# A second DMA queue, issued by ScalarE, for every other weight tile of a streaming encoder block on eight cores

### What does this kernel compute?

```python
def rms_norm(x, gain):
    return x * lax.rsqrt(jnp.mean(x * x, axis=-1, keepdims=True) + EPS) * gain

# SEQ = 512, D_MODEL = 2048, D_FF = 5632, DEPTH = 1, all float32
for l in range(DEPTH):
    h = rms_norm(h_res, norm_mix[l])
    proj = h @ w_in[l]
    u, v = proj[..., :SSM_WIDTH], proj[..., SSM_WIDTH:]
    y_ssm = s5_mixer(u, ...)        # diagonal state-space scan, then a GLU
    y_pool = pool_mixer(v, ...)     # trailing windows of 2, 4, 8, 16
    h_res = h_res + jnp.concatenate([y_ssm, y_pool], axis=-1) @ w_out[l]
    h = rms_norm(h_res, norm_ffn[l])
    ff = jax.nn.silu(h @ w_gate[l]) * (h @ w_up[l])
    h_res = h_res + ff @ w_down[l]
return rms_norm(h_res, norm_final)
```

### What was edited?

From tile 57 on the odd tiles (57, 59, ... 171: 58 of them) are no longer issued by SyncE but by ScalarE, on its own DMA queue. ScalarE issues them in groups behind its copy `F` of a block: four behind that of block 0, six behind each of blocks 1 to 9, none behind block 10. The waits, slots and transfers are otherwise those of before. With the numbering above, the copy of block i (i over 0) comes after tile 45 + 12i and the group behind it is tiles 53 + 12i, 55 + 12i, ... 63 + 12i.

```diff
+
+BESIDE = range(57, TILES, 2)
 GFIN_AT = 53
 MIXED = [8, 9]
 
@@ -536,7 +538,8 @@
             load(39)
             load(40)
             for n in range(41, TILES):
-                load(n)
+                if n not in BESIDE:
+                    load(n)
                 if n == GFIN_AT:
                     sp.wait_ge(s_rdy, 2 * ROUNDS)
                     for h in range(2):
@@ -699,6 +702,12 @@
                         wait_tile(act, AT["down", r - 2, 3])
                     nc.scalar.copy(F[r % 2][:, :, :].rearrange("p n t -> p (n t)"), ps[:, 6 + r % 2, 0:4 * OWN]) \
                         .then_inc(F_rdy, 1)
+
+
+            def load_beside(n):
+                slot = RAW_SLOT[n]
+                wait_tile(act, RAW_BEFORE[n])
+                act.dma_start(raw[slot][:, :], weights[weight_tiles(n)]).then_inc(raw_full[slot], 16)
 
 
             act.wait_ge(scratch_rdy, 1)
@@ -791,6 +800,8 @@
             for i in range(FB):
                 small_act("silu", i)
                 small_act("F", i)
+                for n in BESIDE[6 * i - 2 if i else 0:6 * i + 4]:
+                    load_beside(n)
             table_set(ACT.Sqrt)
```

### What does the profiler show before the change?

How to read it: one execution, slowest core, us unless ns; L and a number is a source line. 1 busy time by engine, 2 the same in 40 slices (tenths; PEclk the granted TensorE clock), 3 DMA queues, 4 the chain that set the end, 5 groups by cost and what they waited for, 6 DMA issues and landing times.

```text
span 629.8 us, 8642 instructions; the slowest of 8 cores (619.5 to 629.8 us)
## 1 busy us (share of the span) xinstructions
PE 469.7 (75%) x3298; PEld 280.1 (44%) x3298; DVE 191.8 (30%) x515; ACT 91.9 (15%) x154; POOL 3.9 (1%) x8
## 2 busy tenths in 40 slices
PE   6899999989878489999666566576666566666564
PEld 2676776767635144655242333324233232333321
DVE  3788597898978912000000000000000000000001
ACT  3750654201401031000000000000000000000011
POOL 0010000000000000000000000000000000000000
PEclk9599999979989779999999999999999999999998
DMA  8979997208998999999999999999999999999991
GB/s 233 329 274 314 281 332 272 70 0 271 338 327 286 325 327 322 340 340 342 340 337 338 342 339 339 337 337 340 328 344 333 338 336 335 339 339 340 336 327 58
DMA packets 26648, 190.83 MB, mean 303 GB/s; under 512 B 2976, under 2 KB 2976, under 8 KB 3744
## 3 DMA queue, kind: packets, MB, share of 16 engines
q1 hardware_dynamic: 26608, 190.28, 89.8%
HBM read 189.74 MB, written 0.52 MB: 302 GB/s over the span
## 4 chain that ended last, share of the span: by engine, by line
SPq 45%; PE 21%; DMA 19%; DVE 8%; issue 5%; ACT 1%; DVEq 0%; ACTq 0%
SPq L481 45%; DMA raw<-weights 17%; PE ps L1451 7%; PE ps L1620 3%; PE ps L1621 3%; PE ps L1622 3%; DMA raw<-x_rows 2%; PE ps L1509 2%; PE ps L1474 2%; DVE hT L837 1%; DVE lam_tmp L837 1%; PE ps L1555 1%; DVE lam L1068 1%; DVE lam L837 1%; DVE ZT L837 1%
## 5 line engine op out<-in xcount | busy, mean ns | idle before, releaser
L1451 PE MATMUL ps<-raw,H 128*64 128x256 f32 x1408 | 166.7, 383 | 78.2 <-DMA raw<-weights 78.2
L1451 PEld LDWEIGHTS ps<-raw,H 128*64 128x64 f32 x1408 | 108.3, 137 | 139.6 <-issue 109.8
L1451 PE MATMUL ps<-raw,F 128*64 128x512 f32 x352 | 84.8, 601 | 41.2 <-DMA raw<-weights 41.2
L1345 DVE SCALAR_TENSOR_TENSOR fr<-ps,fin,sl 128x256 f32<-128x256 f32 x11 | 5.3, 483 | 345.4 <-PE ps L1451 345.4
L1451 PEld LDWEIGHTS ps<-raw,F 128*64 128x64 f32 x352 | 25.1, 136 | 89.9 <-issue 89.8
L1620 PE MATMUL ps<-w_hi,H_hi 128*128 128x512 f32 x128 | 55.5, 433 | 3.9 <-DVE w_lo L868 3.9
L1621 PE MATMUL ps<-w_lo,H_hi 128*128 128x512 f32 x128 | 52.1, 407 | 0.0
L1622 PE MATMUL ps<-w_hi,H_lo 128*128 128x512 f32 x128 | 52.0, 406 | 0.0
L1620 PEld LDWEIGHTS ps<-w_hi,H_hi 128*128 128x128 f32 x128 | 25.3, 197 | 14.4 <-issue 9.0
L700 ACT COPY F<-ps 128x256 f32<-128x256 f32 x11 | 4.1, 372 | 180.0 <-PE ps L1459 180.0
L693 ACT ACTIVATE sl<-ps,fin 128x256 f32<-128x256 f32 x11 | 5.2, 473 | 167.4 <-PE ps L1451 167.4
(11 more groups left out here) (162 smaller groups left out, 365.7 us busy)
## 6 DMA issues: line engine op xcount, KB each, us to landing
raw<-weights SPq DMA_DIRECT2D x169, 1024.0 KB, 32.7
xs<-xT SPq DMA_DIRECT2D x4, 1024.0 KB, 13.2
raw<-x_rows SPq DMA_DIRECT2D x4, 1024.0 KB, 19.7
bb<-blocks SPq DMA_DIRECT2D x1, 1536.0 KB, 16.7
near<-x_near SPq DMA_DIRECT2D x1, 640.0 KB, 7.2
c_in<-c_in SPq DMA_DIRECT2D x1, 512.0 KB, 8.4
res_row<-x_own SPq DMA_DIRECT2D x1, 512.0 KB, 17.5
gfin<-norm_final SPq DMA_DIRECT2D x2, 256.0 KB, 11.6
```

What stands on the lines that cost most here:

```text
L1451: ins = mm(ps[OWN * h:OWN * h + OWN, bank, at_:at_ + n], stationary, moving[:, n * h:n * h + n], start=first, stop=last)
```

### What were the times without the change?

| | before |
|---|---|
| time, median of 2 runs | 635.53 us (631.64 and 639.42) |
| the profiled execution | 631.87 us, span of its slowest core 629.8 us |
| spans of the 8 cores | 619.5 to 629.8 us |
| busy TensorE / VectorE / ScalarE | 469.7 / 191.8 / 91.9 us |
| mean rate of the DMA queues | 303 GB/s, 190.83 MB |
| granted TensorE clock, slowest core | 0.958 |

### What was predicted before the run?

The prediction took the kernel to be bound by the transfer of the weights, at an unchanged rate: 635.5 - 0 + 2.4 us for the end, given as about 637 us, range 629 to 649; within 2%: 0.77.

### What happened to the run time?

New time over old: 1.0104, so slower.

The changed kernel takes 640.86 us (median of 20 runs) against 635.06 us for the kernel before (19 runs): ratio 1.0104, 95% interval 1.0074 to 1.0134. By the ratio it is slower by about 6.6 us. Every ratio in this document leaves out executions in a slower state of the chip, in which the cores of one die get a lower clock, so it is not quite the quotient of the medians, which are over all runs. The profiled execution took 640.73 us, its slowest core (core 5) 639.1 us; that of the kernel before was one of its faster ones (631.87 us, slowest core 629.8 us), so the two profiles lie 9.3 us apart and not 6.6.

What follows compares the result with a forecast made beforehand.

Steps and rivals of the forecast that it cites:

- The transfer bounds it and its rate does not change: From 340 to 520 us: DMA share 1.00 at 337 to 339 GB/s, 3.1 us a tile, rate unchanged, cost 0.
- the two rivals that the prediction named: Over 116 tiles from 57: 4% more rate, 622 us (over 2% faster: 0.08); 4% less, 650 us (over 2% slower: 0.15).
- SyncE's long issues were a full queue and not a bottleneck: SyncE's weight issues: median 2.49 us from a full queue, not slow issuing; only 8.9 us of slot waits in 370.
- ScalarE can issue at no cost: ScalarE's groups of odd tiles: with 2.1 us of work in 90, issuing costs nothing that counts and doesn't block.
- The end costs 2.4 us because the odd tiles are ahead: Last tiles: odd ones some three ahead, last three even ones at 3.1 us each; 13.7 against 11.3 us, plus 2.4.

### Why was the prediction right, and where a step of it failed?

The main cause of the loss is the order of arrival. With the change the even tiles, which SyncE issues, reach SBUF 20 to 38 us before TensorE can use them, because the odd tile in front of each, which ScalarE issues, is not there yet. TensorE takes tiles strictly in order, so it stands about nine tiles behind the even ones (7 to 11, depending on the core), and when the last bytes have landed it still has work to do. The products behind the last landing take 12.2 us on the slowest core instead of 2.1, and 8.9 instead of 2.1 as the median of the cores. In the two profiles that is the whole difference: the slowest core's span grew by 9.3 us, with 10.1 us more behind the last landing, which itself came 1.0 us earlier, and 0.2 us more after TensorE's last product. The loss by the ratio is smaller, 6.6 us (1.04%), since the profiled execution of the kernel before was one of its faster ones. A kernel with a single queue that issued its tiles in the changed kernel's order of arrival lost the same (ratio 1.0113, 1.0086 to 1.0140, on a second chip, on which the change itself lost about 1.0%); the change with only the last 24 tiles given back to SyncE lost nothing (1.0004, 0.9986 to 1.0022).

**The transfer bounds it and its rate does not change: right.** The prediction took one tile per 3.1 us at 337 to 339 GB/s on either side. With the change the rate was 337 to 338 GB/s at a DMA share of 0.99 to 1.00, and from 340 to 560 us the two queues moved 168 to 169 GB/s each, by the packets in the trace. From the landing of tile 56 to the last landing it took 362.7 us with the change and 361.7 us before, on the second chip 360.5 and 362.4 us. The Trainium skill, "DMA: Bandwidth & Descriptors", section "Issuing engines are not separate DMA queues", says that transfers begun from different engines run on the same 16 DMA engines and interleave, and that several issuers save only the issue time. The traces agree: 338 GB/s with one queue and with two. Neither of the two rivals that the prediction named, a rate higher or lower by 4% with two queues, came about.

**SyncE's long issues were a full queue and not a bottleneck: right.** The prediction read SyncE's issues of 2.49 us as waiting room in a queue that was full anyway. With half of the tiles gone an issue fell to a median of 0.33 us, and SyncE then waited 304.0 us for slots instead of 8.9. The time did not get better by it.

**ScalarE can issue at no cost: right.** A group of six issues took it 3.1 us, with a block of twelve tiles taking 37 us.

**The end costs 2.4 us because the odd tiles are ahead: this is the step that failed, in sign of the lead and in size.** The prediction took the odd tiles to be three ahead, so that the last three even ones arrive alone with two tiles of work each. It is the even ones that lead, by nine. On the slowest core ScalarE's first group was issued at 261.9 us, when SyncE had already issued its tiles up to 68, and SyncE's tiles 58 and 60 had landed; tile 57 landed at 273.5 us, beside tile 66. From there the two queues get equal shares, and equal shares keep a lead once it exists. So not the last three but ten tiles stood behind TensorE's last wait. At 1.75 us a tile (six down tiles in 10.52 us at full clock) ten tiles are 17.5 us; during them 9.6 us of transfer were still to come (608.9 to 618.5 us), which leaves 7.9 us behind the last landing where the kernel before has 2.1: an estimate of about 6 us, not 2.4. That the time rises, that it rises at the end, because one stream leads the other, and that it stays within 2% was right; how much was off by 2.8 times (6.6 against 2.4 us). The time fell inside the wide range of 629 to 649 us with the wrong stream in front, and that part is luck: a lead of either stream leaves work at the end, so the sign came out right all the same. The sum itself comes to 637.9 us (635.5 + 2.4), which was given as 637.

**What the prediction did not have: the clock.** With two tiles at a time the granted clock in the feed-forward part was 0.80 to 0.88, where the kernel before had 0.98 to 1.00, and swapping neighbours on one queue lowered it as well (0.90 to 0.93, on the second chip, where the kernel before had 0.93 to 1.00 and the change 0.89 to 0.93), so it is the rhythm of pairs and not the second queue. While TensorE waits for landings, this costs nothing: with the last 24 tiles on SyncE two cores ran at 0.81 to the end, at 2.33 us a tile, waited for each of its last tiles, and the kernel was as fast as before (ratio 1.0004). It costs where tiles stand behind the last landing. On one die of the changed kernel the cores ran at 0.91 to 0.96 between 570 and 610 us and had 6.5 to 7.6 us behind the last landing; on the other they ran at 0.76 to 0.82 and had 10.1 to 12.2 us. Ten or twelve tiles followed the last wait on either, so about 4 us of core 5's tail go with its clock (12.2 us against the 7.9 estimated above at full clock). The same six down tiles took 10.52 us on core 0 and 12.83 us on core 5:

```profile
614.81 10.52 PE L1462 MATMUL ps<-raw,F 128*64 128x512 f32 x48
617.86 12.83 PE L1462 MATMUL ps<-raw,F 128*64 128x512 f32 x48
```

That the low clock lengthens the tail is read from cores of one execution; no run held the order and changed the clock alone.

With ScalarE's tiles issued as early as their slots were free, the ratio was 1.0067, where 1.000 to 1.005 was expected. The first odd tile was issued only some 5 to 7 us sooner. That brought the lead of the even tiles from 7 to 9 down to 3 to 5, and there it stayed to the end, so about two thirds of the loss stayed too. It fits a lead that is set by when the second stream starts. A start early enough to leave no lead was not tried.

### What carries over to other kernels?

Where a consumer takes tiles in order and the transfer is the bound, a second queue adds no rate; it only decides in which order tiles arrive, and a stream that leads the other leaves its lead as work at the end. Look at the wait in front of each tile: one wait for every tile is the healthy picture, one wait for two says that one stream leads. If a second queue must be used, give the last tiles to one queue: with the last 24 on one queue the whole loss was gone. Beginning the second queue earlier helps (a lead of 3 to 5 tiles instead of 7 to 9, and a loss of 0.67% instead of about 1%); that a start together with the first stream would remove the loss is not shown.

### What did the runs show of the hardware that was not expected?

A second stream that starts late does not catch up while both queues have work: on the slowest core of the changed kernel tile 57 landed beside 66 (273.5 and 273.7 us), and 155 beside 164 (583.6 and 583.5 us), the same nine tiles 310 us later. On the other cores the lead is 7 to 11 tiles and changes by two at most. With the second stream begun some 5 to 7 us sooner it is 3 to 5, and it keeps that too.

TensorE's clock depends on how the same work is spread. One tile of 1.95 us, then 1.1 us idle, held 0.98 to 1.00 on one chip and 0.93 to 1.00 on another; two tiles together, then 1 to 3 us idle, gave 0.80 to 0.93, with single tiles of 3.4 to 3.7 us in between (43 of the 656 tiles from 90 to 171 on the eight cores of the changed kernel), which are near the 1.2 GHz level, against 1.95 us at 2.4 GHz. Beside this there is a steady value of 0.81 in which every tile takes 2.33 us, with no half-speed tile among them: on cores 4 and 5 of the kernel with the last 24 tiles on SyncE it began while TensorE worked through its backlog without a pause, and it stayed when the waits came back. The Trainium skill, "TensorE: Matmul & The Clock Gate", section "Seeing it yourself", states a peak-current limit that takes a whole die to 13/16 of the clock, 81.2%. The value agrees with 0.81. The reach doesn't here: from 560 to 600 us, with the last 24 tiles on SyncE, core 4 had 0.81 and core 6 of the same die had 1.00:

```profile
560.00:600.00 40.00, 32.37 (x223) 16.85 (x221) 0.97 (x2) 2.71 (x5) 0.00 (x0) 1.00 1.00 340
```

All four cores of that die were at work without a pause from 560 to 570 us (10.00 us busy in 10). What puts two of them at 0.81 and leaves two at 1.00 was not tested.
